# The products with the values in the first block's attention, issued one step later

### What is the reference?

```python
def mla_attend(q_nope, q_rope, k_nope, k_rope, v):
    s = jnp.einsum('bqhd,bkhd->bhqk', q_nope, k_nope) + jnp.einsum('bqhr,bkr->bhqk', q_rope, k_rope)
    p = jax.nn.softmax(s.astype(jnp.float32) * SOFTMAX_SCALE, axis=-1).astype(v.dtype)
    return jnp.einsum('bhqk,bkhd->bqhd', p, v)
...
for l in range(DEPTH):
    ...
    att_l = blocked_attention(qn_l, qr_l, k_nope_all, k_rope_all, v_all)
    ...
    if not last:
        ...
        att_c = mla_attend(qn_c, qr_c, kn_c, kr_c, v_c).reshape(b, -1, MLA_WIDTH)
```

### Which lines change?

TensorE's stream has the values of a pair of steps one step later than before. Before, values of steps 2b and 2b+1 came in the step whose number is 2b + LAG + 2, right after the turn of 2b+1 and the next score; now they come in step 2b + LAG + 3, one turn and one score further on. Within that step they stay between the score and the turn. ScalarE's copy of a finished pair of heads moves to the same step. The loops run to the same step number as before, and nothing else is altered.

```diff
         def after_score(a):
-            if a >= LAG + 2 and (a - LAG) % 2 == 0:
-                values((a - LAG - 2) // 2)
+            if a >= LAG + 3 and (a - LAG) % 2:
+                values((a - LAG - 3) // 2)
             if LAG <= a < n_steps + LAG:
                 turn(a - LAG)
...
         def result(a):
-            if a >= LAG + 2 and (a - LAG) % 2 == 0:
-                b = (a - LAG - 2) // 2
+            if a >= LAG + 3 and (a - LAG) % 2:
+                b = (a - LAG - 3) // 2
                 pair, part, i = half_part(b)
                 if i in (3, 5):
```

### What did one profiled run look like?

One profiled execution on the slowest core, in us unless ns is written; L12 is line 12 of the kernel. 1 busy time (PEld: TensorE's weight loads), 2 busy tenths in 40 slices (PEclk: granted clock), 3 DMA queues, 4 the chain that ended last, 5 costly groups with the idle time before them and its releaser, 6 DMA issues.

```text
span 3428.9 us, 42192 instructions
## 1 busy us (share of the span) xinstructions
PE 3220.2 (94%) x17354; PEld 2536.4 (74%) x17354; DVE 1548.0 (45%) x2331; ACT 1166.6 (34%) x1892; POOL 166.5 (5%) x222
## 2 busy tenths in 40 slices
PE   7898899999999899999999999999999888899998
PEld 5655577887888656678887777877888676688886
DVE  2144535425445345464545444235334456453444
ACT  3134433313223234442434442234222335432232
POOL 0012200000000012100000010000000004100000
PEclk9899999999999899999998999889999999999999
DMA  6500013333212110122232101112223121132231
GB/s 242 208 26 1 1 50 129 118 117 141 68 57 75 65 55 1 37 81 92 95 103 71 62 32 44 38 62 99 87 97 98 56 84 38 68 99 97 94 98 56
DMA packets 74029, 269.26 MB, mean 79 GB/s; under 512 B 9064, under 2 KB 9832, under 8 KB 72560
## 3 DMA queue, kind: packets, MB, share of 16 engines
q1 hardware_dynamic: 73840, 266.57, 22.7%
HBM read 264.44 MB, written 2.10 MB: 78 GB/s over the span
## 4 chain that ended last, share of the span: by engine, by line
PE 83%; DVE 7%; issue 4%; ACT 3%; DMA 1%; POOL 1%; SPq 0%; ACTq 0%; DVEq 0%; POOLq 0%
PE PS L393 63%; PE PS L1285 2%; PE PS L1262 2%; PE PS L1188 2%; PE PS L480 2%; DVE room L1468 1%; PE PS L1272 1%; PE PS L585 1%; PE PS L1242 1%; POOL room L2584 1%; DMA RING<-in_stream 1%; PE PS L640 1%; DMA room<-in_w_ada 1%; PE PS L2910 1%; DVE H L2804 1%
## 5 line engine op out<-in xcount | busy, mean ns | idle before, releaser
L393 PE MATMUL PS<-room,WHI 128*128 128x512 f32 (+1 forms) x7200 | 2044.9, 381 | 58.3 <-DVE room L715 13.8
L393 PEld LDWEIGHTS PS<-room,WHI 128*128 128x128 f32 x7200 | 1272.7, 191 | 350.9 <-issue 91.8
L393 PE MATMUL PS<-room,WLO 128*128 128x512 f32 (+1 forms) x3600 | 1247.3, 376 | 0.0
L393 PEld LDWEIGHTS PS<-room,WLO 128*128 128x128 f32 x3600 | 641.0, 191 | 127.2
L349 DVE TENSOR_TENSOR WLO<-RING,WHI 128x1024 fp32r<-128x1024 f32 x371 | 455.0, 1227 | 374.4 <-ACT WHI L340 373.2
L340 ACT ACTIVATE WHI<-RING 128x1024 fp32r<-128x1024 f32 x371 | 390.1, 1054 | 544.5 <-PE PS L393 534.6
L831 DVE SCALAR_TENSOR_TENSOR H<-PS,VEC,H 128x511 f32<-128x511 f32 (+1 forms) x132 | 83.1, 657 | 309.0 <-ACT H L809 309.0
L809 ACT ACTIVATE H<-PS,VEC 128x512 f32<-128x512 f32 (+1 forms) x132 | 88.4, 704 | 350.5 <-PE PS L393 350.5
L1262 PE MATMUL PS<-room 96*128 96x256 f32 (+1 forms) x432 | 154.3, 476 | 11.2 <-ACT SQ L1373 7.7
L774 DVE SCALAR_TENSOR_TENSOR X<-PS,MOD,X 128x512 f32<-128x512 f32 x96 | 60.5, 658 | 221.6 <-PE PS L393 221.5
L1468 DVE TENSOR_REDUCE room<-PS 128x1 f32<-128x768 f32 (+1 forms) x120 | 101.9, 849 | 100.8 <-PE PS L1262 100.3
(11 more groups left out here) (354 smaller groups left out, 2667.4 us busy)
## 6 DMA issues: line engine op xcount, KB each, us to landing
RING<-in_stream SPq DMA_DIRECT2D x370, 512.0 KB, 3.5
room<-in_w_ada SPq DMA_DIRECT2D x84, 512.0 KB, 5.6
H<-in_w_ada SPq DMA_DIRECT2D x12, 512.0 KB, 4.5
room<-in_consts SPq DMA_DIRECT2D x4, 1024.0 KB, 9.7
room<-in_wq SPq DMA_DIRECT2D x2, 1728.0 KB, 6.9
X<-in_x_in SPq DMA_DIRECT2D x2, 1536.0 KB, 9.5
room<-in_wple SPq DMA_DIRECT2D x2, 1024.0 KB, 5.0
out_dram<-H SPq DMA_DIRECT2D x8, 256.0 KB, 2.0
```

Source lines behind the costliest of these rows:

```text
L393: mm = pe.matmul(acc, wt[:, w], xt[:, k * xw + lo:k * xw + lo + q], start=(k == 0 and z == 0), stop=(k == kt - 1 and z == 2))
```

### How fast was the old version?

| what | value |
|---|---|
| median of 3 runs | 3435.2 us (3422.32 to 3440.33) |
| profiled execution, its own time | 3431.05 us |
| its span | 3428.9 us |
| granted TensorE clock, mean | 0.963 |
| PE busy | 3220.2 us (94%) |
| DVE busy | 1548.0 us (45%) |
| ACT busy | 1166.6 us (34%) |
| chain that ended last: PE | 83% |
| attention stretch of the first layer, 217 to 420 us: PE busy | 180.41 of 203.00 us, clock 1.00 |
| attention stretch of the second layer, 1220 to 1430 us: PE busy | 190.04 of 210.00 us, clock 1.00 |

### Did it help?

New time over old: 0.9898, so faster.

The changed kernel takes 3394.5 us (median of 4 runs, 3389.57 to 3397.15) against 3435.3 us for the kernel before (median of 4 runs), 1.2% less by these two medians. The ratio on record is 0.9898, interval 0.9868 to 0.9927, so 1.0% less, and against 19 further runs of the kernel before (median 3428.2 us) it is 1.0% as well. The forecast was 3408 in a range of 3393 to 3427. The profiled execution has a span of 3387.4 us at a mean granted clock of 0.965 (before 3428.9 us at 0.963).

What follows compares the result with a forecast made beforehand. TensorE was taken to bound the attention steps; 25.1 us idle before the values plus 7.7 of drain, 33 at most, less 6, left 27 us saved: 3408 us predicted, range 3393 to 3427.

Steps and rivals of the forecast that it cites:

- What bounds the stretch: Attention steps: TensorE is the limit; no other engine and no transfer limits these stretches.
- the gap before the values: Attention, before the values: TensorE waits for ScalarE's copy of the turn just before, done only after the exponential; 25.1 us idle.
- No new wait in the turn: Full-width steps: values between each score and the next turn let copies finish in time, some 0.5 us to spare.
- The strongest way to no gain: ScalarE's and VectorE's queues run later than counted, every second turn waits for its banks; time near 3433, no separate chance.
- The gain of a pair: Full-width pair of attention steps: 6.09 us falls to 5.41, 0.68 less, from 0.51 idle time and 0.17 pipeline drain.
- The step that failed: TensorE's second score in a pair: from its start to the values should take 1.29 us instead of 1.97.
- 0.17 us beyond the idle time: Pipeline drain saved in each of about 45 attention pairs, 7.7 us, on top of the 25.1 us idle time.
- The 6 us taken off: Deduction of 6 us: 256-key context steps hide the copy less, and steps beside a projection keep waits for banks.
- The sum: Whole attention: 25.1 us idle plus 7.7 is 33 us at most, less 6 leaves 27 us, wholly on the path.

### Why was the prediction right, and which terms were off?

The change makes the kernel about 1% faster (3394.5 us, against a median of 3428.2 over 19 runs of the kernel before), and the main cause is one wait. TensorE had to wait for ScalarE's copy of the last turned tiles before it could multiply by the values, because that copy stood in ScalarE's queue behind the exponential of the newest score. TensorE idled 25.1 us before the values in the kernel before and 1.2 us with the change. Three runs hold this up. With only ScalarE's order changed, the copy ahead of the exponential and TensorE's order untouched, the two attention stretches lost 24.6 us. With the values issued two steps later they lost 22.8. With the values kept in their old step but put behind the turn, the wait before them also went, but the turn then waited 0.55 us in each full-width pair, and the attention became 5 us longer.

- **What bounds the stretch.** The forecast took TensorE as the limit and the gap before the values as its one regular gap. That held: the busy time of TensorE in the second attention is 162.2 us before and 160.0 after, while the stretch went from 179.4 to 165.5.
- **No new wait in the turn.** It was argued that with values between each score and the next turn the copies come in time, with 0.5 us to spare. The tighter of the two turns has 0.53 us. The strongest way to no gain, the wait moving to the turn, is what the run with the values behind the turn showed; the change is not that order.
- **The gain of a pair.** 0.68 us was forecast (6.09 to 5.41) for a full-width pair of steps, and 0.58 was measured (to 5.50 or 5.51). The step that failed is the pace from the start of a score to the start of the values: it was set equal to that from a score to a turn, 1.29 us, and it is 1.38 or 1.39 (1254.43 to 1255.81 is one such stretch). The forecast put 0.17 us beyond the idle time on about 45 pairs, 7.7 us in all. It is 0.08 us, and fewer pairs gained: ScalarE's copy was waited for 17 times in the second layer and 22 times in the first, where 11 of the 22 stood before the shorter values of the context steps. On some 27 full-width waits the 0.08 makes an estimated 2 us. In the second layer 17 times 0.58 is 9.9 us, which is what that layer lost with the values two steps later (9.8), and nearly what it lost with the copy first (10.4); what the change gained beyond that has another cause, below.
- **The 6 us taken off.** This term was too large. It assumed that context steps keep part of the wait and that steps beside a projection keep their waits for banks. Ahead of the context steps' values the wait of 0.73 us for ScalarE went altogether, at the price of waits for GpSimd ahead of some turns, 0.9 us in all. And the changed kernel has its values in the other step of a pair, where they cover part of the waits for banks.

That last point is a second, smaller cause. TensorE's waits in the second attention, from the waits view (us in total, times, longest); before:

```profile
PE PS L1285 <- ACT room L1345: 8.0, 17, 0.5
PE PS L1262 <- ACT SQ L1373: 3.4, 4, 1.1
PE PS L1285 <- DVE room L1448: 1.5, 2, 0.7
PE PS L1188 <- ACT SQ L1373: 1.3, 2, 0.6
```

With the values two steps later, so in the same step of a pair as before:

```profile
PE PS L1262 <- ACT SQ L1373: 3.4, 4, 1.1
PE PS L1272 <- ACT room L1345: 1.8, 1, 1.8
PE PS L1188 <- ACT SQ L1373: 1.3, 2, 0.6
```

With the change:

```profile
PE PS L1262 <- DVE room L1424: 1.8, 2, 1.0
PE PS L1262 <- ACT room L1373: 0.9, 1, 0.9
PE PS L1285 <- DVE room L1448: 0.7, 1, 0.7
...
PE PS L1262 <- ACT SQ L1373: 0.2, 1, 0.2
```

The 3.4 and 1.3 us in which scores and projections (L1188) wait for an exponential to free their banks survive with the values two steps later, and shrink to 0.2 and nothing with the change, where the values stand ahead of the waiting projection and give the exponential its time. In exchange VectorE's copy of the projected keys (L1424) now makes scores wait 1.8 us. The balance, 2.7 us, is most of why the second attention lost 13.9 us with the change, but 9.8 with the values two steps later and 10.4 with the copy first; waits at the end of the stretch make up most of what is left. In the first attention the exchange is poorer: waits for that copy grew from 1.8 to 6.3 us, waits for the exponential fell from 4.3 to 0.2.

- **The sum.** 27 us were forecast, 33 less 6. The attention stretches gave 27.5 as profiled, and 30.9 with the 3.4 us that half clock took in the changed kernel; taken at full clock in the same way, the copy first gave 25.6 and the values two steps later 24.5. Span times mean clock, over all runs, is lower by 30.6 us. The gain beyond the idle time was put too high and the deduction too high, and that the two errors partly met is luck. TensorE's listed waits fell by 25.9 us in the two stretches, 23.9 of them before the values; the remaining 5 of the 30.9 us stand in no listed wait, and only the estimated 2 us above are accounted for. The measured 3394.5 is lower than 3408 for one more reason that the forecast did not have: the granted clock in unchanged stages. The stage behind the second attention took 2004.3 us before and 1994.4 after, with 186.2 and 165.7 us at half clock; taken at full clock it is 1911.2 and 1911.5 us.

The pairs are measured here from start to start of TensorE's instructions, not by idle time, and the two differ: the idle before the values was 0.50 or 0.51 us, the gain of a pair 0.58. The page "Perfetto Trace Analysis" of the Trainium skill, in Per-engine timelines, says that TensorE's start times are reported and its end times estimated from the instruction's size. The rows here fit that: the values start 1.39 us behind a score of 1.46 us, before its stated end.

### What carries over to other kernels?

An engine that waits for a copy waits for whatever stands ahead of that copy in the copying engine's queue: look there first, as moving the copy in ScalarE's stream gave most of what moving the consumer in TensorE's gave (25.5 and 30.6 us of span times mean clock). When work is moved to cover a wait, count for each consumer of the same result what now lies in between; ahead of the turn the values hide the wait, behind it they do not. And where steps alternate, which of the two holds the movable work decides which irregular waits it covers (3 to 4 us in one layer here).

### What did the runs show of the hardware that was not expected?

The same kernel on the same chip took from 3418 to 3436 us over 19 runs, and its span times mean granted clock stayed at 3302.8 with a standard deviation of 2.8 (3416.3 at 0.967 and 3434.1 at 0.962 both make 3303.6). A difference of 10 us in a stage that a change does not touch is therefore to be checked against the clock before it is explained.

In the changed kernel the clock fell to half during a wait of 2.58 us for VectorE's copy of the keys: the clock records have it from 286.21 to 293.04 us. The timeline of the first attention:

```profile
286.86 2.90 PE L1262 MATMUL PS<-room 96*128 96x512 f32 x4 [2.58 <-DVE room L1424]
289.69 2.83 PE L1285 MATMUL PS<-room 128*64 128x128 f32 x24
292.45 0.69 PE L1272 MATMUL PS<-ID,room 128*128 128x128 f32 x2
...
295.88 0.66 PE L1285 MATMUL PS<-room 128*64 128x128 f32 x8
```

The score took 2.90 us instead of 1.46 and the values 2.83 instead of 1.53. In the kernel before, the same wait was 0.88 us and the clock stayed at 1.00. But the changed kernel has a wait of the same length once more, 75 us later, and there the clock stayed at 1.00 and the score and the values took their usual time:

```profile
362.27 1.53 PE L1262 MATMUL PS<-room 96*128 96x512 f32 x4 [2.58 <-DVE room L1424]
363.73 1.53 PE L1285 MATMUL PS<-room 128*64 128x128 f32 x24
```

So the length of the wait alone does not decide it, and whether the wait is what made the clock fall the first time was not tried.
